# Channel stage of a decoder layer: down accumulators one step apart, modulated copies on ScalarE

**Trace summary.** The page is one execution under the profiler, slowest core; times in us unless marked ns, Lnnn a source line. Parts: engine busy times, 40 slices in busy tenths (PEclk is TensorE's granted clock), DMA queues, the critical chain, the costliest instruction groups (busy, mean ns, idle before and its releaser), DMA issues. The chain is left out here.

```text
span 2572.6 us, 55068 instructions; the slowest of 8 cores (2517.3 to 2572.6 us)
## 1 busy us (share of the span) xinstructions
PE 2183.4 (85%) x18611; PEld 1405.1 (55%) x18611; DVE 1206.9 (47%) x2833; ACT 1257.0 (49%) x1942; POOL 718.2 (28%) x617
## 2 busy tenths in 40 slices
PE   6878878867867988888888656999999999999998
PEld 1434434445545555555555434666666666666665
DVE  0455656457635444424331123555555555555554
ACT  1444535436657788888888712232323333232322
POOL 4256353034533323222221221111111111111111
PEclk8999989968989999999999977999999999999999
DMA  9823425346868321202010163000000000000000
GB/s 243 177 92 93 134 90 130 71 96 105 124 124 128 78 82 36 64 26 74 18 59 18 58 234 118 34 34 34 34 34 34 34 34 34 34 34 34 34 18 34
DMA packets 65116, 190.71 MB, mean 74 GB/s; under 512 B 10856, under 2 KB 36912, under 8 KB 61952
## 3 DMA queue, kind: packets, MB, share of 16 engines
q1 hardware_dynamic: 56688, 157.34, 19.2%
q0 software_dynamic: 8160, 29.86, 9.0%
HBM read 172.99 MB, written 61.64 MB: 91 GB/s over the span
## 5 line engine op out<-in xcount | busy, mean ns | idle before, releaser
L947 ACT ACTIVATE m_PT<-m_slot 128x1024 bf16<-128x1024 f32 (+2 forms) x768 | 722.4, 976 | 210.9 <-PE m_sum L887 68.5
L1245 ACT ACTIVATE f_A<-f_ring,pv 128x256 f32<-128x256 f32 x352 | 166.8, 474 | 714.6 <-PE f_ring L1209 714.6
L1213 PE MATMUL f_ring<-f_hT,f_wf 128*128 128x256 bf16 x2816 | 369.1, 273 | 50.5 <-DVE f_act L1286 43.8
L1209 PE MATMUL f_ring<-f_hT,f_wf 128*128 128x258 bf16 x2816 | 373.8, 274 | 21.9 <-DVE f_act L1286 17.2
L1277 DVE SCALAR_TENSOR_TENSOR f_t<-f_ring,pv,f_A 128x256 f32<-128x256 f32 x352 | 170.1, 483 | 469.4 <-ACT f_A L1245 469.4
L856 PE MATMUL m_slot<-m_qS,m_ksT 128*128 128x512 bf16 (+3 forms) x1152 | 334.9, 366 | 56.6 <-ACT m_PT L947 43.1
L1194 PE MATMUL f_down<-f_wf,f_act 128*128 128x512 bf16 x1408 | 357.0, 380 | 0.0
L887 PEld LDWEIGHTS m_sum<-w_V,m_PT 128*128 128x128 bf16 x5424 | 261.0, 99 | 155.7 <-issue 42.6
L1209 PEld LDWEIGHTS f_ring<-f_hT,f_wf 128*128 128x128 bf16 x2816 | 271.9, 98 | 132.7 <-issue 41.0
L1213 PEld LDWEIGHTS f_ring<-f_hT,f_wf 128*128 128x128 bf16 x2816 | 270.0, 98 | 104.7 <-issue 67.3
L887 PE MATMUL m_sum<-w_V,m_PT 128*128 128x65 bf16 x5424 | 292.8, 196 | 34.7 <-DVE m_tmp L993 20.0
(11 more groups left out here) (181 smaller groups left out, 2739.0 us busy)
## 6 DMA issues: line engine op xcount, KB each, us to landing
p_wr<-w_ada SPq DMA_DIRECT2D x8, 2304.0 KB, 12.3
w_ffn_scratch<-w_ffn POOLq DMA_DIRECT2D x22, 768.0 KB, 13.2
f_wf<-w_ffn_scratch SPq DMA_DIRECT2D x22, 768.0 KB, 25.4
w_early<-x SPq DMA_DIRECT2D x32, 512.0 KB, 11.6
m_xr<-x SPq DMA_DIRECT2D x32, 512.0 KB, 10.3
out<-m_xr SPq DMA_DIRECT2D x32, 512.0 KB, 2.8
f_x1t<-out SPq DMA_DIRECT2D x16, 1024.0 KB, 5.0
out<-f_x1t SPq DMA_DIRECT2D x16, 1024.0 KB, 4.0
```

The lines of the kernel that those rows point to most:

```text
L947: E.activation(out=PT[p % 3][:, 0:n], in_=slot[p % len(SLOTB)][:, 0:n], func=AF.Exp).then_inc(s_exp, 1)
L1209: m = E.matmul(out=b[:, 0:TBF + 2], lhsT=wg(c, kc), rhs=hT[:, kc, :], start=(kc == 0), stop=(kc == 7))
L1213: m = E.matmul(out=b[:, 0:TBF], lhsT=wu(c, kc), rhs=hT[:, kc, 2:TBF + 2], start=(kc == 0), stop=(kc == 7))
L1245: E.activation(out=A0[k % 3][:], in_=ring[place["G", fb, c] % 4][:, 0:TBF], func=AF.Identity, scale=fw(0, c)).then_inc(s_A, 1)
```

**Old kernel.**

| | us |
|---|---|
| median of 3 runs | 2562.05 (2553.83 to 2566.2) |
| profiled execution | 2575.26 |
| span of its slowest core (core 2) | 2572.6 |
| spans of all cores | 2517.3 to 2572.6 |
| PE / DVE / ACT / POOL busy | 2183.4 / 1206.9 / 1257.0 / 718.2 |

**Task.**

```python
h2 = rms_norm(x, norm2_g) * (1.0 + sc2) + sh2
g_pre = causal_dwconv(h2 @ w_ffn_gate, conv_ffn_w)          # width 3, per channel, over positions
x = x + g2 * ((jax.nn.silu(g_pre) * (h2 @ w_ffn_up)) @ w_ffn_down)   # inner width 2816
```

**Patch.** The down matmuls are handed out singly. Accumulator i of step c is issued max(c, 1) + 3 + i steps after the block's first, so that the four accumulators finish a block in four successive steps and start the next one two steps after they finished. VectorE reads one accumulator in each of the steps 3, 4, 5 and 6, the first three on a new semaphore `s_dlast`. `mod_h` moves from VectorE, where it stood after the act of steps 11 and 14, to ScalarE, where it stands at the head of steps 11 and 14, before A; for block 0 it stands after ScalarE's squares.

```diff
-            def down_steps(c):
-                if c < 3:
-                    return [c - 3]
-                return {3: [], 4: [], 5: [0, 1], 6: [2, 3]}.get(c, [c - 3])
+            down_at = {}
+            for fb in range(NFB):
+                for c in range(NFF):
+                    for i in range(4):
+                        down_at.setdefault(fb * NFF + max(c, 1) + 3 + i, []).append((fb, c, i))
...
-                    def down_mm(fb, c):
+                    def down_mm(fb, c, i):
                         k = fb * NFF + c
                         E.wait_ge(s_actd, k + 1)
-                        for i in range(4):
-                            if c == 0 and fb > 0:
-                                E.wait_ge(s_dev, 4 * (fb - 1) + i + 1)
-                            m = E.matmul(out=down[i][:], ...)
-                        m.then_inc(s_dn, 1)
+                        if c == 0 and fb > 0:
+                            E.wait_ge(s_dev, 4 * (fb - 1) + i + 1)
+                        m = E.matmul(out=down[i][:], ...)
+                        if i == 3:
+                            m.then_inc(s_dn, 1)
+                        elif c == NFF - 1:
+                            m.then_inc(s_dlast, 1)
...
 (ScalarE)
+                    def mod_h(fb, i):
+                        E.wait_ge(s_tp, 2 * fb + i + 1)
+                        ...
+                            d = E.activation(out=hTs[fb % 2][:, fc, 2:TBF + 2], in_=b[:, f, :], func=AF.Identity, scale=ab[:, 8 + fc:9 + fc],
+                                             bias=mod[:, 8 + fc:9 + fc])
+                        d.then_inc(s_hT, 1)
                     prep(0)
+                    mod_h(0, 0)
+                    mod_h(0, 1)
                     for k in range(NFB * NFF + 1):
                         fb, c = k // NFF, k % NFF
+                        if c == 11 and fb + 1 < NFB:
+                            mod_h(fb + 1, 0)
+                        if c == 14 and fb + 1 < NFB:
+                            mod_h(fb + 1, 1)
...
 (VectorE: mod_h and its calls are gone)
                     def read_down(fb, i):
-                        if i == 0:
+                        if i < 3:
+                            E.wait_ge(s_dlast, 3 * fb + i + 1)
+                        else:
                             E.wait_ge(s_dn, NFF * (fb + 1))
...
-                        if c in (3, 4) and fb > 0:
-                            read_down(fb - 1, 2 * c - 6)
-                            read_down(fb - 1, 2 * c - 5)
+                        if c in (3, 4, 5, 6) and fb > 0:
+                            read_down(fb - 1, c - 3)
```

More of the change, by code:

```diff
@@ L1149, in build_program @@
             s_dn, s_dev, s_xa, s_pool = sem("f_down_mm"), sem("f_down_read"), sem("f_x_add"), sem("f_pool_step")
+            s_dlast = sem("f_down_full")
             order = [("T", 0, i) for i in range(2)]
@@ L1186, in transposes @@
                         m.then_inc(s_tp, 1)
-                    def down_mm(fb, c):
+                    def down_mm(fb, c, i):
                         k = fb * NFF + c
                         E.wait_ge(s_actd, k + 1)
-                        for i in range(4):
-                            if c == 0 and fb > 0:
-                                E.wait_ge(s_dev, 4 * (fb - 1) + i + 1)
-                            m = E.matmul(out=down[i][:], lhsT=act[k % NA][:, (i // 2) * 128:(i // 2 + 1) * 128], rhs=wd(c, i % 2), start=(c == 0),
-                                         stop=(c == NFF - 1))
-                        m.then_inc(s_dn, 1)
+                        if c == 0 and fb > 0:
+                            E.wait_ge(s_dev, 4 * (fb - 1) + i + 1)
+                        m = E.matmul(out=down[i][:], lhsT=act[k % NA][:, (i // 2) * 128:(i // 2 + 1) * 128], rhs=wd(c, i % 2), start=(c == 0),
+                                     stop=(c == NFF - 1))
+                        if i == 3:
+                            m.then_inc(s_dn, 1)
+                        elif c == NFF - 1:
+                            m.then_inc(s_dlast, 1)
                     transposes(0, 0)
@@ L1214, in _ @@
                             m.then_inc(s_u, 1)
[L1215 to L1219, removed]
+                            for d in down_at.get(fb * NFF + c, []):
+                                down_mm(*d)
                             if ("T", fb + 1, 0) in place and c == 10:
@@ L1223, in _ @@
                                 transposes(fb + 1, 1)
-                    for dc in range(-3, 0):
-                        down_mm(NFB - 1, NFF + dc)
+                    for k in range(NFB * NFF, NFB * NFF + 7):
+                        for d in down_at.get(k, []):
+                            down_mm(*d)
                 @block.scalar
@@ L1236, in prep @@
                             E.activation(out=junk[:, s, :], in_=x1t[i][:, s, :], func=AF.Square, accum_out=ss[:, s:s + 1]).then_inc(s_ssq, 1)
+                    def mod_h(fb, i):
+                        E.wait_ge(s_tp, 2 * fb + i + 1)
+                        b = ring[place["T", fb, i] % 4][:].bitcast(BF16).rearrange("p (f t) -> p f t", f=4)
+                        for f in range(4):
+                            fc = 4 * i + f
+                            d = E.activation(out=hTs[fb % 2][:, fc, 2:TBF + 2], in_=b[:, f, :], func=AF.Identity, scale=ab[:, 8 + fc:9 + fc],
+                                             bias=mod[:, 8 + fc:9 + fc])
+                        d.then_inc(s_hT, 1)
                     prep(0)
+                    mod_h(0, 0)
+                    mod_h(0, 1)
                     for k in range(NFB * NFF + 1):
                         fb, c = k // NFF, k % NFF
+                        if c == 11 and fb + 1 < NFB:
+                            mod_h(fb + 1, 0)
+                        if c == 14 and fb + 1 < NFB:
+                            mod_h(fb + 1, 1)
                         if k < NFB * NFF:
@@ L1268, in read_down @@
                         E.tensor_tensor(out=tmpd[i][:], in0=down[i][:], in1=g2row[:, (i % 2) * 512:(i % 2) * 512 + 512], op=ALU.mult).then_inc(s_dev, 1)
-                    mod_h(0, 0)
-                    mod_h(0, 1)
                     for k in range(NFB * NFF + 1):
```

**Predicted.** TensorE, busy 924.61 of 967 us in the channel stage, was taken as the bound. Terms of 20.9 + 0.65 - 8.1 = 13.4 us off 2562.05 gave 2548.6 us, range 2535 to 2564.

**Outcome.** Faster: a run takes 0.54% less time than it did.

The changed kernel takes 0.9946 of the time before, 95% interval 0.9924 to 0.9967; medians of 20 runs each 2551.03 and 2562.14 us. That is 13.8 us by the ratio (8.5 to 19.5), and the interval excludes no change. The ratio is taken from the runs in which neither die fell behind at a lower granted clock (14 of the changed kernel's 20), the medians from all. The forecast was 13.4 us, 2548.6 us.

The account below looks back on a forecast made before the run.

Parts of the forecast that it names:

- the boundary: Between blocks, up groups of steps 4 and 5 stall; spreading the reads regains 1.39 us at 15 boundaries, 20.9 us.
- the copies: At 30 transpose groups, modulated copies moved to ScalarE delay the next up group 0.27 us each, costing 8.1 us.
- the stall of 0 to 0.05: At a block boundary, the up group of step 4 comes 0.22 us early against a margin of 0.20 us.
- x_n and the queues of SyncE and GpSimd: Last read two steps later: x_n still precedes the first transpose; store and next load move about 4 us; cost 0.
- the margin of 1.1: Time in us between the end of x_n and the first transpose, shrinking from 6.6 but holding; cost 0.
- one wait of 1.1 to 1.3 us: Sign of being right: gate groups of steps 12 and 15, behind the transposes, wait once on VectorE's f_act.
- Block 0: First block: three fewer down matmuls after its wait for x, 0.22 us each, 0.65 us gained.
- a drop of the clock: TensorE's granted clock stays 1.00 from 842 to 1470 us; a drop got no chance of its own.
- A (cheap copies): Copies at the transposes spaced 0.36 us; total gain 26.6 us, time 2535; chance 0.13.
- B (dear copies): Copies at the transposes delay ScalarE and eat the gain; without overlap 2563 us, at 0.68 us each 2576; chance 0.10.
- C (the reads still stop TensorE): At boundaries, up groups of steps 4 and 6 stall 0.3 us each; 9 us back, 2558; chance 0.10.
- D (late x_n): Last read slips one step, x_n misses the first transpose by 1.5 us; 23 us back, 2572; chance 0.07.

Follow-up runs that it names:

- the half done alone: Against the kernel before, only the down accumulators run one step apart, while VectorE keeps the modulated copies; ratio 0.9895.
- the kernels above: The follow-up kernels, each an edit of the changed kernel or of the kernel before; timed ratios to the kernel before from 0.9749 to 1.0042.
- one turn of two lines: Changed kernel with ScalarE making silu of the previous step ahead of A, and VectorE its act ahead of the current step's taps; 2499.45 us, ratio 0.9749.

**Why the prediction was right, point by point.**

*The number.* The two large terms make 20.9 - 8.1 = 12.8 us, and the stretch in which they act measured 13.0: the boundary gave 0.8 us less than predicted and the copies cost 1.0 less, so the two misses cancel. That the ratio's 13.8 lies within 0.4 of the 13.4 is chance, as its interval reaches from 8.5 to 19.5.

*The boundary.* Right in mechanism; the size slightly high: 20.9 us predicted, 20.1 measured by the half done alone, 1.34 in place of 1.39 us a block. 0.03 of that is U(4), which has the stall of 0 to 0.05 that was named as possible and then not summed.

*x_n and the queues of SyncE and GpSimd.* Right: x_n ends 1873.63 - 1872.41 = 1.2 us before the first transpose, and the margin of 1.1 by the prediction's counting was measured as 1.09. No wait of TensorE for the later store and load is listed.

*The copies.* Right in mechanism and place: they cost, and by way of A(11) and act(10). Of the size two parts were a little off: the first copy started 0.10 and not 0.08 us after the transposes, and the copies stood 0.453 us apart (1876.15 less 1874.34, over four) and not 0.47. So A(11) came 0.61 and not 0.66 us late. The cost was 0.24 us each by the difference of the changed kernel and the first half alone (7.1 us over 30), 0.27 predicted. The expectation of one wait of 1.1 to 1.3 us ahead of G(12) and G(15) missed in detail: most are 1.16, but the longest is 1.5, and four of the 34 are waits of about 0.4 us ahead of G(11) or G(14). Ahead of the longest, VectorE's second tap starts 0.46 us after the first ends, in most steps 0.11; the trace does not say what holds it. That G(11) and G(14) stall at all, by 0.25 us, the prediction did not see; as the stall is there before and after, the forecast did not depend on it.

*Block 0.* Half of it shows. The six down matmuls that now come behind the last up group cost nothing: 16.1 us from the last gate group to the end both times. The three fewer between the end of the long wait and the last gate group were priced at 0.22 us each, the price at the full clock. They are missing right behind U(6), though, where four take 1.70 us (1549.27 to 1550.97), 0.43 each, at a granted clock of 0.50. The prediction gave a drop of the clock no chance, by a stretch of an earlier stage; in block 0 both kernels have one, after waits of 26.77 and 21.33 us. From U(6) to G(8) the kernel before takes 7.95 and the changed one 6.93 us, but the kernels above take 5.89 to 7.30 with the new order and 7.26 to 7.95 with the old, so the size of the term, 0.65 or 1.0, is not shown.

*The price of a copy, and its engine.* By the price in the Trainium skill, "ScalarE: Activation LUTs", section What ACT_TABLE_LOAD costs, the sum was 10.8 us; the measured spacing of 0.453 is nearer to the rows' 0.47 than to the estimate of 0.49 by that page of the Trainium skill. The rule of the same page of the Trainium skill, section Rules for kernel authors, multiplies and adds on VectorE, did hold in this kernel before and as changed: the copies alone on ScalarE are 0.4% slower. It stopped holding once their place was another: behind silu they are 10.7 us better than on VectorE (950.2 against 960.9), by the traces; the timed ratios, 0.9858 and 0.9895, do not tell these two apart.

*The rivals.* A (cheap copies) fell by the spacing of 0.453 us, B (dear copies) by the overlap that it doubted: four copies took 1.93 us and not four times 0.57. C (the reads still stop TensorE) fell by the missing waits, D (late x_n) by the 1.09 us left.

**What to carry to other kernels.**

When work is moved to another engine, ask what stands behind it in that engine's queue, not how long the operations are: the same four copies cost 0.24 us a group ahead of A, gain behind silu, and cost nothing once act no longer hangs on A. Before spreading or moving work to feed a bound engine, look whether the operation it waits for is merely queued behind work it does not need; one turn of two lines was worth 49 us here, more than three times the change. Halves of a change deserve a time each: this one was a gain of 20 and a loss of 7.

**What the runs showed of the hardware.**

An ACTIVATE of 256 columns with scale and bias both per partition took 564 ns and one with the scale alone 475; with the scale alone, f32 in and out also took 475. GpSimd's multiply of 256 columns took 0.93 us where 1024 took 2.85, 2.5 ns a column by the difference, which leaves an estimated 0.29 us that do not depend on the size. TensorE idled 1.16 us twice in most blocks of the changed kernel (1.5 at the longest), and the granted clock of 1551 to 2500 us was 1.00 (the 2.4 GHz level). Behind the one idle time of 21.33 us, in block 0, it was 0.50 (the 1.2 GHz level) for the next 3.4 us, and an up group took 1.66 us (1547.61 to 1549.27) in place of 0.88.
